# Two-layer decoder trunk: attention values one head later, and other PSUM banks for the second group of heads

## The edit

The values of a head come four turns behind its scores instead of three, with a fourth buffer for the transposed weights (PT). The second queries are projected into banks 4 to 7; the outputs of the second eight heads go to banks 0 and 1, and the transposed head outputs to banks 2 and 3. Scaling, transposing and splitting of the first eight heads' outputs move one turn back (on VectorE scaling from turn 11 to 12, splitting from 13 to 14). The last head's values leave the loop and stand behind the output product's first part (12 matmuls). Two of the waits ahead of that product are left out, those for head 14's scores and head 15's weights; the second comes later through the values of head 15.

```diff
@@ -295,7 +295,7 @@
         SRING = 4
         S = [A[4][:, 384 * i:384 * i + 384] for i in range(SRING)]
         O = [hbuf, A[0][:, 0:T * 512].rearrange("p (t n) -> p t n", t=T)]
-        PT = [XN[:, 0, 0:384], XN[:, 0, 384:768], XN[:, 1, 0:384]]
+        PT = [XN[:, n // 2, 384 * (n % 2):384 * (n % 2) + 384] for n in range(4)]
         cosT, sinT = rope[:, 0, :], rope[:, 1, :]
         rtmp = A[4][:, 1536:2048]
 
@@ -592,8 +592,12 @@
                     for t, last in enumerate(token_product(key, half, [acc[2 * t + c][:, :] for t in range(T)], 0, 0)):
                         if half:
                             last.then_inc(sem("acc_full"), 1)
-                        if half == c == 0 and t == 1 and name == "oab":
-                            heads_T(1)
+                        if half == c == 0 and name == "oab":
+                            if t == 0:
+                                values(NH - 1)
+                            else:
+                                heads_T(1)
+                                evacuated(pe, ("p", NH - 3))
                         elif half == 0 and c == 1 and t == 0 and name == "oc":
                             pe.wait_ge(sem("hgrn_ready"), 2)
                             transposed_part(XN, "hgrn_out", range(KD // 4, KD // 2))
@@ -679,8 +683,8 @@
                 if at == 0:
                     for t in range(T):
                         evacuated(pe, (("va", "vb")[half], t))
-                        claim(("o", half, t), outputs)
-                pt, v = PT[h % 3], V[:, :, HD * h:HD * h + HD]
+                        claim(("o", half, t), (outputs, beside)[half])
+                pt, v = PT[h % 4], V[:, :, HD * h:HD * h + HD]
                 banks = [work.where[("o", half, t)][0] for t in range(T)]
                 o = [psum[b][:, HD * at:HD * at + HD] for b in banks]
                 first = nc.tensor.matmul(o[0], pt[:, 0:P], v[:, 0, :], start=True, stop=True)
@@ -696,7 +700,7 @@
 
                 pe.wait_ge(sem("heads_scaled"), half + 1)
                 for j in range(2):
-                    ps, b = claim(("heads", half, j), beside)
+                    ps, b = claim(("heads", half, j), outputs)
                     for kk in range(2):
                         for t in range(T):
                             at = P * (2 * j + kk)
@@ -705,7 +709,7 @@
 
             def later_projections():
 
-                yield from project_T_steps("ab", 3, "qb", beside)
+                yield from project_T_steps("ab", 3, "qb", side)
                 yield from project_T_steps("ab", 4, "kb", beside)
                 yield from project_steps("ab", 5, "vb", beside)
 
@@ -719,15 +723,15 @@
                     next(pieces, None)
                 if 2 <= i < NH + 2:
                     probs_T(i - 2)
-                if i >= 3:
-                    values(i - 3)
-                if i == 12:
+                if i >= 4:
+                    values(i - 4)
+                if i == 13:
                     heads_T(0)
             assert next(pieces, "done") == "done"
 
-            for h in range(NH - 2, NH):
-                evacuated(pe, ("s", h))
-                evacuated(pe, ("p", h))
+            evacuated(pe, ("s", NH - 1))
+            evacuated(pe, ("p", NH - 2))
+            assert {work.where[key][0] for key in (("s", NH - 1), ("p", NH - 2))} == {WORK, WORK + 2}
             for j in range(2):
                 evacuated(pe, ("heads", 0, j))
             out_rows("oab", 0, 0)
@@ -1240,7 +1244,7 @@
                     copy_T("kb", K["b"], 1.0)
                 if i in (4, 6, 8):
                     high("oab", *((0, 0), (1, 0), (0, 1))[(i - 4) // 2])
-                if i == 13:
+                if i == 14:
                     heads_high(0)
 
             def heads_high(half):
@@ -1262,14 +1266,14 @@
                             .then_inc(sem("exp_ready"), 1)
                 if 2 <= i < NH + 2:
                     h = i - 2
-                    if h >= 3:
-                        half, at = divmod(h - 3, NHA)
+                    if h >= 4:
+                        half, at = divmod(h - 4, NHA)
                         if at == NHA - 1:
                             act.wait_ge(*product_of(("o", half, T - 1)))
                         else:
                             act.wait_ge(sem("head_values"), (NHA - 1) * half + at + 1)
                     ps, b = product(act, ("p", h))
-                    nc.scalar.activation(PT[h % 3], ps[:, 0:3 * P], ACT.Copy).then_inc(bank_free(b), 1)
+                    nc.scalar.activation(PT[h % 4], ps[:, 0:3 * P], ACT.Copy).then_inc(bank_free(b), 1)
                 beside_head(i)
 
             act.wait_ge(sem("lb_max"), 1)
@@ -1713,9 +1717,9 @@
                     low("oab", *((0, 0), (1, 0), (0, 1))[(i - 5) // 2])
                 if i == 8:
                     copy_tokens("vb", V, 512)
-                if i == 11:
+                if i == 12:
                     heads_scaled(0)
-                if i == 13:
+                if i == 14:
                     heads_low(0)
 
             for i in range(NH):
```

## The computation

```python
def _mixer_ab(h, positions, w_in, f_bias, w_out):
    proj = h @ w_in
    qa, ka, va, qb, kb, vb, f_logit = jnp.split(proj, splits, axis=-1)
    ...
    for window, dilation in DILATED_CONFIGS:      # (128, 1), (512, 4), (2048, 16)
        o_i, lse_i = _dilated_branch(qa, ka, va, window, dilation)
    ...
    mix = jax.nn.softmax(jnp.stack(lses, axis=0), axis=0)
    out_a = jnp.sum(mix[..., None] * jnp.stack(outs, axis=0), axis=0).astype(h.dtype)
    logf = jax.nn.log_sigmoid((f_logit + f_bias).astype(jnp.float32)).transpose(0, 2, 1)
    out_b = _forgetting_attention(bhsd(heads(qb, N_HEADS_B)) * scale, ...)  # softmax(q k + c_t - c_s) v, causal
    o = jnp.concatenate([out_a, out_b], axis=1)
    o = o.transpose(0, 2, 1, 3).reshape(B_, S_, WIDTH_AB)
    return o @ w_out

def reference(...):
    # layer 0: x += _mixer_ab(norm(x)); x += swiglu(norm(x))
    # layer 1: x += _mixer_c(norm(x)) (gated recurrence); x += top-2-of-8 expert swiglu(norm(x))
    return _rmsnorm(x, norm_final)
```

## Baseline

| | before |
|---|---|
| median of 3 runs, us | 1524.18 (1523.5 to 1524.8) |
| profiled execution, its own time, us | 1528.8 |
| its span in the profile, us | 1526.9 |
| busy: TensorE, weight loads, VectorE, ScalarE | 1478.4 (97%), 1244.9 (82%), 1169.9 (77%), 977.7 (64%) |
| mean granted TensorE clock | 0.992 |

### One profiled run, no edit

One profiled execution on the slowest core, in us unless ns is written; L12 is line 12 of the kernel. 1 busy time (PEld: TensorE's weight loads), 2 busy tenths in 40 slices (PEclk: granted clock), 3 DMA queues, 4 the chain that ended last, 5 costly groups with the idle time before them and its releaser, 6 DMA issues. The chain is left out here.

```text
span 1526.9 us, 18688 instructions
## 1 busy us (share of the span) xinstructions
PE 1478.4 (97%) x7699; PEld 1244.9 (82%) x7699; DVE 1169.9 (77%) x1026; ACT 977.7 (64%) x845; POOL 8.0 (1%) x12
## 2 busy tenths in 40 slices
PE   4998999999999899999999999999999999999996
PEld 3887888888988788888888888888888888888885
DVE  4555555555776798898889889889889888988984
ACT  4455544445256586776777677677677677767764
POOL 1000000000000000000000000000000000000000
PEclk9998999999999999999999999999999999999999
DMA  9342365554444399999999999999999999999990
GB/s 319 121 142 75 103 221 174 192 193 155 146 143 150 139 404 361 359 359 374 331 373 365 336 368 355 351 359 358 351 356 371 352 342 376 358 333 379 357 347 32
DMA packets 149438, 430.46 MB, mean 282 GB/s; under 512 B 9897, under 2 KB 32730, under 8 KB 149338
## 3 DMA queue, kind: packets, MB, share of 16 engines
q1 hardware_dynamic: 146560, 427.33, 77.5%
q10 hardware_dynamic: 2786, 1.87, 0.5%
HBM read 428.11 MB, written 1.05 MB: 281 GB/s over the span
## 5 line engine op out<-in xcount | busy, mean ns | idle before, releaser
L1938 DVE TENSOR_TENSOR hi_lo_e<-raw,hi_lo_e 128x2048 fp32r<-128x2048 f32 x168 | 383.3, 2291 | 93.3 <-ACT hi_lo_e L1406 92.3
L1938 DVE TENSOR_TENSOR hi_lo<-raw,hi_lo 128x2048 fp32r<-128x2048 f32 x168 | 381.4, 2288 | 27.7 <-ACT hi_lo L1406 27.6
L1406 ACT ACTIVATE hi_lo_e<-raw 128x2048 fp32r<-128x2048 f32 x168 | 321.9, 1918 | 115.6 <-PE work L530 67.4
L1406 ACT ACTIVATE hi_lo<-raw 128x2048 fp32r<-128x2048 f32 x168 | 321.8, 1918 | 95.3 <-PE work L530 63.3
L528 PE MATMUL work<-hi_lo,xt 128*128 128x512 f32 x776 | 308.4, 397 | 0.7 <-DVE hi_lo L346 0.4
L530 PE MATMUL work<-hi_lo,xt 128*128 128x512 f32 x776 | 303.1, 391 | 0.0
L529 PE MATMUL work<-hi_lo,xt 128*128 128x512 f32 x776 | 302.8, 390 | 0.0
L346 DVE TENSOR_TENSOR hi_lo<-raw,hi_lo 128x2048 fp32r<-128x2048 f32 x69 | 157.8, 2290 | 91.1 <-ACT hi_lo L340 91.0
L340 ACT ACTIVATE hi_lo<-raw 128x2048 fp32r<-128x2048 f32 x69 | 131.5, 1911 | 78.9 <-PE acc L530 40.3
L530 PEld LDWEIGHTS work<-hi_lo,xt 128*128 128x128 f32 x776 | 145.7, 188 | 30.9
L528 PEld LDWEIGHTS work<-hi_lo,xt 128*128 128x128 f32 x776 | 145.9, 188 | 30.2 <-issue 0.8
(11 more groups left out here) (291 smaller groups left out, 1842.2 us busy)
## 6 DMA issues: line engine op xcount, KB each, us to landing
raw<-in_w_gate_moe SPq DMA_DIRECT2D x112, 1024.0 KB, 7.0
raw<-in_w_up_moe SPq DMA_DIRECT2D x112, 1024.0 KB, 7.3
raw<-in_w_down_moe SPq DMA_DIRECT2D x112, 1024.0 KB, 7.3
raw<-in_w_in_c SPq DMA_DIRECT2D x32, 512.0 KB, 4.6
raw<-in_w_in_ab SPq DMA_DIRECT2D x24, 512.0 KB, 9.1
raw<-in_w_gate_ffn SPq DMA_DIRECT2D x22, 512.0 KB, 3.9
raw<-in_w_up_ffn SPq DMA_DIRECT2D x22, 512.0 KB, 5.0
raw<-in_w_down_ffn SPq DMA_DIRECT2D x22, 512.0 KB, 4.4
```

Of the source, the lines that this page charges most:

```text
L1406: nc.scalar.activation(ring_slot(c)[0], raw[:, raw_slot(c), :], ACT.Copy).then_inc(sem("split_hi"), 1)
L1938: nc.vector.tensor_tensor(low_, raw[:, raw_slot(c), :], high_.bitcast(F32), ALU.subtract).then_inc(sem("split_lo"), 1)
```

## Timing with the edit

About level: a run takes 0.41% less time than it did.

| | before | after |
|---|---|---|
| median, us | 1524.8 (7 runs, 1523.5 to 1529.7) | 1519.44 (7 runs, 1517.85 to 1520.96) |
| profiled execution, us | 1528.8 | 1518.58 |
| its span, us | 1526.9 | 1516.7 |
| TensorE busy, us | 1478.4 | 1471.2 |
| mean granted clock | 0.992 | 0.993 |

The ratio to before is 0.9959, 95% interval 0.9945 to 0.9973: 6.2 us faster, with 4.1 to 8.4 in the interval. The plain medians are 5.4 us apart; two of the seven executions of the kernel before stand well above its median, at 1528.5 and 1529.7 us. The two profiled executions are 10.2 us apart, more than the ratio says, because executions of the kernel before differ by some 8 us among themselves; what of these 10.2 us is clock has to be taken out before the rest is read.

The account below looks back on a forecast made before the run. TensorE bounds the kernel, held here by a chain through VectorE and ScalarE. Product 6.6 us earlier, less 0.6 for head 15's values and 1.5 for the clock, gives 4.5 us: 1519.6 us, range 1516 to 1523.

Parts of the forecast that it names:

- most of the values' waits for the copies: Heads 8 to 15: values wait for copies of their weights, 4.8 us in six waits; most of these were to go.
- the 2.3 us wait for the scaling: Wait until the first eight heads are scaled and their banks free; free banks for the second eight were to remove it.
- the tail, from head 8's scores to the output product: Heads 8 to 15, where the whole gain was expected: 4.5 us after the clock, near 8 without its fall.
- Head 11's maximum: On VectorE, nearly without a gap from about 119 to 131 us: was to stay at 129.08 us.
- The wait ahead of head 15's transposes: VectorE takes two subtractions before head 15's maximum, so these transposes still wait some 2.3 us (1.8 us before).
- The product: Output product after the heads: was to start near 142.5 instead of 149.10 us, 6.6 us earlier.
- the last head's values, moved behind: Head 15's values, 0.6 us, go into the output product, leaving 6.0 us of the 6.6.
- The clock: Expected to fall again, now wholly inside the output product, costing about 3.4 us against 1.9 us before.
- the 1.5 us that the sum took off for it: Part of the gain given back to the clock's fall inside the output product, leaving 4.5 us.
- The strongest way to a slower time: Longer wait for head 15, low clock through tail and product: 8 us against 6 saved, 1526.5 us; slower by over 0.2%: 0.05.

## Review

### Why the total was right and its parts were not

The time forecast was 1519.6 us and the measured one 1519.44 (ratio 0.9959, interval 0.9945 to 0.9973), and the direction held. That the two times agree to 0.2 us is luck. The gain was forecast at 4.5 us and measured at 6.2 by the ratio and 5.4 by the medians, against a kernel before whose median was 0.6 us higher this time. The way to it failed in two steps: one cause was left out, and one was counted whose worth no run could measure. The two errors go in opposite directions.

**The main cause is the two moves of PSUM banks:** the second queries into banks 4 to 7, and the outputs of heads 8 to 15 and the transposed head outputs into banks that are free by then. With both alone, values where they were and the last head ahead of the output product, the ratio was 0.9967 (0.9953 to 0.9981): 5.0 us of 6.2.

**Left out: the second queries' banks.** The prediction began at 94 us, inside the loop over the heads, and put this part of the diff at nothing. Before, the queries' target bank was still being read by the rotation of the first queries: VectorE ended at 70.14 us, TensorE started at 70.24 after 1.86 us of idle. It waited 0.67 us more ahead of the next projection, whose bank ScalarE was still copying from. With this one line alone the ratio was 0.9978, 3.4 us (1.5 to 5.2); with all of the change but this line it was 0.9979, against 0.9959 with it. The wait carried the label "issue" and no releaser, and a list of waits from 94 us on could not show it. The executions at a low clock went with it: over all kernels whose clocks were recorded for every execution, 20 of 70 with the queries in banks 0 and 1 have a mean granted clock of 0.990 or less, and none of 42 with the queries in banks 4 to 7. Half clock behind the 1.86 us wait is the likely link; it is not shown, since only one execution of each kernel has a trace.

**Wrong: that most of the values' waits for the copies would go and their time be gained.** A head's values need ScalarE's copy of its transposed weights. These waits did leave their place, 4.8 us in six waits, but with the values three turns behind again and the rest of the change kept, the time was 1519.84 us and the ratio 0.9959 (0.9943 to 0.9974), no measurable difference. TensorE's idle time from 60 to 150 us was 6.6 us with the earlier values and 6.4 with the later. A turn later, TensorE reaches the transposes, the forget gates' scores and the next projection sooner and waits there. At most 1.4 us of the stretch may be owed to the later values and the last head together.

**Half right: that the 2.3 us wait for the scaling would go.** With the output banks alone, 1.07 us of it stayed as a wait for ScalarE's copy of the same head, so 1.2 us were gained. The profile named the last wait; the one that stood just behind it had to be read as well. In both profiles that have the 2.29 us wait (before, and the queries' banks alone) the clock fell to 0.57 over the 4 us behind it, 1.7 us lost. In the six that have 1.07 us there or nothing it did not fall. The prediction had no term for this fall.

**Half right: the tail, from head 8's scores to the output product.** Its chain held. Head 11's maximum was to stay where it is, and it comes 9.8 us behind head 8's scores before and 9.6 after. The wait ahead of head 15's transposes was forecast at 2.3 us and measured 2.24; the 1.80 us before stood ahead of head 12's values, behind the same two subtractions of VectorE. The product was forecast 6.6 us earlier by the tail alone. It came 10.1 us earlier, of which 4.0 us were there already at head 8's scores (119.25 before, 115.29 after), which leaves 6.1. But 3.2 us of these are clock, not work (0.82 over the 18 us from 131 to 149 before, 1.00 after), 0.6 us are the last head's values, moved behind, and only 2.3 us are waits. As a time, the tail was forecast at 4.5 us and measured 3.2 with all of the change but the queries' banks; the interval, 1.2 to 5.0, does not exclude 4.5.

**The clock: forecast to fall again, inside the product, and to cost about 3.4 us.** In the profile of the changed kernel it did not fall (1.00 from 139 to 160 us). In five of the six test kernels it did, to 0.51 to 0.54 over 7 us, 3.2 to 3.4 us, among them the one that differs from the changed kernel only in the place of the last head (0.54 from 137 to 144 us). So the size was right, and the fall itself, with the 1.5 us that the sum took off for it, is a matter of the execution; the profiled one was spared.

**The strongest way to a slower time,** a longer wait for head 15 and half clock through the tail, did not come: 2.24 us is 0.4 more than the 1.80 before, and the clock stayed at 1.00 through it.

### What to carry to other kernels

When a change moves tiles to other banks, look up for each moved tile who holds the old bank when TensorE comes to it, also where the wait carries the name "issue" or no name. Read the trace from the first instruction that the change touches, and not from where the change seems to act. Running the values one turn later gained nothing measurable here: the idle time appeared under other lines with nearly the same sum (6.4 us for 6.6). Before counting on a deeper software pipeline, check that the engines that feed it have time to spare. Before a wait is counted as a gain, ask which wait ends next in the same place.

### What the runs showed of the hardware

Short waits were followed by half clock in some executions and not in others. The same wait of 1.85 us for the queries' banks was followed by a clock of 0.57 from 71 to 75 us with the output banks alone, and by 1.00 in the changed kernel with only the queries' banks put back; behind the 2.24 us wait for head 15 the clock fell in two kernels and not in the changed one. What decides it stayed open. The rows behind the scaling, before (132 to 136 us) and with the output banks alone (131 to 136 us), where the shorter wait of 1.07 us stands ahead:

```profile
132.00:136.00 4.00, 4.00 (x22) 3.82 (x22) 0.81 (x5) 0.88 (x4) 0.00 (x0) 0.57 0.10 40
```

```profile
131.00:136.00 5.00, 5.00 (x43) 4.90 (x43) 2.17 (x12) 2.12 (x8) 0.00 (x0) 1.00 0.33 133
```

The lower of the two levels, 1.2 GHz, shows in the matmuls of the product too: they start 0.43 us apart at half clock in the kernel before and 0.23 us at 2.4 GHz. The Trainium skill, "TensorE: Matmul & The Clock Gate", section "Terms", puts the penalty at about the time in the low state times (1 - K/N), half of it here, where 1.2 of 2.4 GHz are granted. The rows come near: of 0.43 us, 0.20 are lost, 47%.

The spread of the executions of one kernel goes with the mean clock. Of 27 executions of the kernel before in one series, those with a mean clock of 0.994 or 0.995 took 1523.3 to 1525.4 us and those with 0.989 or 0.990 took 1528.9 to 1531.1. A profiled pair can be 10.2 us apart where the ratio says 6.2.
